# Decoder layer on eight cores: prologue order, DRAM copies of weight slabs in bf16, and the place of the output blocks in the seams

**Trace summary.** How to read it: one execution, slowest core, us unless ns; L and a number is a source line. 1 busy time by engine, 2 the same in 40 slices (tenths; PEclk the granted TensorE clock), 3 DMA queues, 4 the chain that set the end, 5 groups by cost and what they waited for, 6 DMA issues and landing times.

```text
span 2058.3 us, 32221 instructions; the slowest of 8 cores (2027.0 to 2058.3 us)
## 1 busy us (share of the span) xinstructions
PE 1488.9 (72%) x9873; PEld 787.8 (38%) x10050; DVE 1017.0 (49%) x1647; ACT 865.5 (42%) x1665; POOL 541.2 (26%) x736
## 2 busy tenths in 40 slices
PE   0569899585667888567667878937576888966685
PEld 0325555342323444343233444424332444434443
DVE  1517666373456687213125778513246677633233
ACT  1425665242135666332024666523324656532321
POOL 5102233221412244210001334423211324532311
PEclk9869999897888999888788999979888999988997
DMA  8463544576346444498985344697864444488886
GB/s 163 96 131 74 108 103 96 142 133 141 77 109 123 83 86 95 118 160 142 177 172 123 64 83 83 105 215 173 194 140 116 85 95 83 93 184 185 193 166 163
DMA packets 128997, 261.00 MB, mean 127 GB/s; under 512 B 14384, under 2 KB 87408, under 8 KB 110128
## 3 DMA queue, kind: packets, MB, share of 16 engines
q0 software_dynamic: 31552, 170.47, 47.4%
q1 hardware_dynamic: 97280, 88.47, 14.3%
HBM read 391.17 MB, written 38.24 MB: 209 GB/s over the span
## 4 chain that ended last, share of the span: by engine, by line
PE 37%; DMA 27%; DVE 13%; issue 11%; ACT 6%; SPq 3%; POOL 1%; DVEq 1%; ACTq 0%; another core or an unknown queue 0%; POOLq 0%
PE psb L102 30%; DMA ssm_s<-s_h0n 8%; DMA slab<-wcat 4%; DVE cacc L130 4%; PE psb L101 4%; PE psb L105 3%; SPq L152 3%; DMA slab<-cv 3%; DMA s_h0n<-sts 2%; DMA slab<-ck 2%; DVE t L120 2%; DMA A_bc<-alog 1%; ACT E L117 1%; DMA mk_p<-kvf 1%; DMA syd<-s_yd 1%
## 5 line engine op out<-in xcount | busy, mean ns | idle before, releaser
L102 PE MATMUL psb<-hT,slab 128*128 128x512 bf16 x2490 | 607.1, 393 | 49.7 <-DVE CBm L120 12.9
L102 PEld LDWEIGHTS psb<-hT,slab 128*128 128x128 bf16 x2560 | 251.5, 101 | 351.2 <-issue 97.0
L130 DVE SCALAR_TENSOR_TENSOR cacc<-cext,cwT,cacc 128x512 f32<-128x512 f32 x288 | 230.2, 809 | 30.3 <-POOL cext L133 8.1
L120 POOL TENSOR_TENSOR xdd<-xdt,ecd 128x512 bf16<-128x512 bf16 x64 | 69.1, 1080 | 380.7 <-DVE xdt L120 254.8
L152 POOL DMA_DIRECT2D slab<-wcat x146 | 82.5, 566 | 327.1 <-PE psb L102 271.6
L102 PE MATMUL psb<-slab,hT 128*128 128x512 bf16 x500 | 127.0, 402 | 32.5 <-DMA slab<-wcat 21.3
L130 DVE SCALAR_TENSOR_TENSOR MT<-E,CBm 128x512 bf16<-128x512 f32 x128 | 104.9, 830 | 92.2 <-ACT E L117 90.6
L117 ACT ACTIVATE gt<-psb 128x512 f32<-128x512 f32 x96 | 56.2, 596 | 222.5 <-PE psb L102 222.5
L102 PE MATMUL psb<-ysT,slab 128*128 128x512 bf16 x497 | 123.7, 407 | 12.7 <-DMA slab<-wcat 11.6
L120 DVE TENSOR_TENSOR s_h0n<-s_h0n,psb 128x512 f32<-128x512 f32 x64 | 43.0, 684 | 165.6 <-POOL s_h0n L120 104.8
L120 POOL TENSOR_TENSOR s_h0n<-s_h0n,s_cdg 128x512 f32<-128x512 f32 x64 | 67.7, 1065 | 151.2 <-ACT s_h0b L117 151.2
(11 more groups left out here) (312 smaller groups left out, 2754.7 us busy)
## 6 DMA issues: line engine op xcount, KB each, us to landing
slab<-wcat POOLq DMA_DIRECT2D x146, 1024.0 KB, 11.1
s_h0n<-sts SPq DMA_DIRECT2D x64, 256.0 KB, 5.7
ssm_s<-s_h0n SPq DMA_DIRECT2D x64, 256.0 KB, 6.2
xt<-xp SPq DMA_DIRECT2D x24, 512.0 KB, 9.2
slab<-ck POOLq DMA_DIRECT2D x8, 1024.0 KB, 15.5
slab<-cv POOLq DMA_DIRECT2D x8, 1024.0 KB, 17.2
spx<-stg SPq DMA_DIRECT2D x18, 256.0 KB, 3.3
xr<-xp SPq DMA_DIRECT2D x8, 512.0 KB, 13.2
```

The costliest lines, as they stand in the source:

```text
L102: return self.e.matmul(out, lhsT=lhsT, rhs=rhs, start=start, stop=stop)
L120: return Dry() if self.e is None else self.e.tensor_tensor(out=out, in0=in0, in1=in1, op=op)
L130: return Dry() if self.e is None else self.e.scalar_tensor_tensor(out=out, in0=in0, scalar=scalar, in1=in1, op0=op0, op1=op1)
```

**Starting point.**

| quantity | before |
|---|---|
| median of 3 runs (lowest to highest) | 2061.8 us (2056.53 to 2078.95) |
| profiled execution: its time, its span | 2059.82 us, 2058.3 us |
| spans of the cores | 2027.0 to 2058.3 us |
| granted TensorE clock, mean of the slowest core | 0.896 |
| busy: TensorE, VectorE, ScalarE, GpSimd | 1488.9, 1017.0, 865.5, 541.2 us |
| slab loads from `wcat`: number, size as bf16, median to landing | 146, 1024.0 KB, 11.1 us |
| HBM read, written | 391.17 MB, 38.24 MB |

**Reference program.**

```python
def _layer(x, hist_pool, hist_conv, h0, mem_k, mem_v, pos0, ...):
    h = _rmsnorm(x, norm_w)
    proj = jnp.einsum('bld,de->ble', h, w_in)          # 1024 -> 12320 columns
    u_pool, z_pool, z_ssd, xbc, dt_raw, q, z_att, gate_logits = jnp.split(proj, _split_points(), axis=-1)
    y_pool = _pool_mixer(pool_ext, pos0, w_pool_grp, pool_scale) * jax.nn.silu(z_pool)
    xbc_c = jax.nn.silu(_causal_dwconv(conv_ext, conv_w, conv_b))   # 4 taps, 3072 channels
    y_ssm, h_new = _ssd_scan(xs, dt, A, Bm, Cm, h0)                 # chunks of 128
    y_ssd = _rmsnorm(y_ssm * jax.nn.silu(z_ssd), ssd_norm_w)
    y_att = _mem_attention(q, mem_k, mem_v) * jax.nn.silu(z_att)
    merged = (gates[:, :, 0] * (y_pool @ w_pool_out)
              + gates[:, :, 1] * (y_ssd @ w_ssd_out)
              + gates[:, :, 2] * (y_att @ w_att_out))
    return x + merged @ w_out, pool_ext[:, -POOL_HIST:], conv_ext[:, -(CONV_WIDTH - 1):], h_new
# prompt: 2048 rows of 1024 per core, mem_k and mem_v = rmsnorm(mem) @ w_mem_k, @ w_mem_v (256 rows)
# sample: 16 sequences of 8 rows per core, with states and caches read from DRAM
# y_prompt, y_sample = final RMSNorm of x_out; pooling, conv and SSD states, mem_k, mem_v are outputs too
```

**Modification.** It has four parts. (1) The prologue: the first four chunks of x are loaded at once into four buffers (`xt` and `xr`), ahead of the parameters; one slab is loaded at the start and the next three after chunks 1 and 3 have landed; GpSimd takes the roots of the norms before it builds `SelR` and `lhsE`; ScalarE waits for the parameters after the norms instead of before them; values get their own f32 buffers `vf`; the sample rows of slab X0 get their own `stg2` and the rows of a BC slab go out in three transfers instead of six. (2) In each of tile 0's sixteen slots one merge slab (G00 to O1) is copied from DRAM to DRAM and cast from f32 to bf16 (`wb`); all merges and output blocks, those of tile 0 too, load these slabs from `wb`. (3) In the seams the output block j of the tile before follows convolution block j + 1 on TensorE and j + 2 on ScalarE. (4) In the seams GpSimd issues the load behind slab BC0 after the sixth convolution head, and no longer after the last output block's root. The diff, cut to its core:

```diff
@@ -210,6 +210,8 @@
+    wb_d = TT(nc.dram_tensor("wb", [16 * 128, 4096], BF16, kind="Internal"), 4096)
@@ -318,6 +320,13 @@
     k_bf = sb.alloc("k_bf", 2 * 1024, BF16)
+    sb.ptr = at_yp
+    vf = [sb.alloc("vf", 1024, F32)]
+    sb.ptr = at_yp + 4096
+    stg2 = [stg2, sb.alloc("stg2", 512, F32)]
+    sb.ptr = at_yp + 8192
+    vf.append(sb.alloc("vf", 1024, F32))
+    kv = [[kvf.a(mc * 1024 + cb * 512, [1, 512]) for mc in range(2) for cb in range(2)], [vf[mc].a(cb * 512, [1, 512]) for mc in range(2) for cb in range(2)]]
     hfin_at = at_ysT
@@ -362,8 +371,18 @@
             else:
-                e.dma(slabs[n % NSLAB].a(0), wcat_d.a(index * 128 * 4096, [1, 4096])).then_inc(*mark("slab%d_in" % (n % NSLAB), *key, by=16))
+                src, row = wcat_d, index
+                if key[0] != "M" and SLABS.index(key[0]) >= 18 and key[1] >= 0:
+                    src, row = wb_d, SLABS.index(key[0]) - 18
+                    e.wait_ge(*at("wb%d_out" % (row % 2), row))
+                e.dma(slabs[n % NSLAB].a(0), src.a(row * 128 * 4096, [1, 4096])).then_inc(*mark("slab%d_in" % (n % NSLAB), *key, by=16))
             loaded[0] = n + 1
+    def cast_slab(e, row):
+        if row >= 2:
+            e.wait_ge(*at("wb%d_out" % (row % 2), row - 2))
+        e.dma(wb_d.a(row * 128 * 4096, [1, 4096]), wcat_d.a((22 + row) * 128 * 4096, [1, 4096])).then_inc(*mark("wb%d_out" % (row % 2), row, by=16))
@@ -386,7 +405,7 @@
-        load_slabs(e, 1)
+        load_slabs(e, 0)
         e.dma(dtw.a(0, [32, 8], [1, 32]), bass.AP(w_dt_d.h, 0, [[32, 128], [128 * 32, 8], [1, 32]])).then_inc(*mark("dtw_in", by=16))
@@ -396,15 +415,21 @@
         e.memset(chist.a(0), 0.0).then_inc(*mark("const", "ident"))
-        load_slabs(e, NSLAB - 1)
         e.memset(ones_f.a(0), 1.0)
         e.memset(tri_p.a(0), 1.0)
-        e.memset(gt_p.a(0), 1.0)
+        e.memset(gt_p.a(0), 1.0).then_inc(*nxt())
+        e.wait_ge(*last())
+        e.asel(tri_p.a(0), tri_p.a(0), [[1, 128]], ALU.is_ge, 0.0, 0, -1)
+        e.asel(gt_p.a(0), gt_p.a(0), [[-1, 128]], ALU.is_gt, 0.0, 0, 1).then_inc(*mark("const", "tri"))
+        e.wait_ge(*at("xt1_in", 0, 1))
+        e.wait_ge(*at("xr1_in", 0, 3))
+        load_slabs(e, NSLAB - 1)
+        for j in range(4):
+            pool_root(e, 0, j)
+        pool_root(e, "s", 0)
         e.memset(SelR.a(0), 0.0)
...
         e.wait_ge(*last())
-        e.asel(tri_p.a(0), tri_p.a(0), [[1, 128]], ALU.is_ge, 0.0, 0, -1)
-        e.asel(gt_p.a(0), gt_p.a(0), [[-1, 128]], ALU.is_gt, 0.0, 0, 1)
         e.asel(lhsE.a(0, [128, 4], [1, 128]), lhsE.a(0, [128, 4], [1, 128]), [[-3, 4], [0, 128]], ALU.is_ge, 0.0, -96, 1).then_inc(*nxt())
@@ -458,15 +482,22 @@
+    def xt_of(n):
+        return xr[n - 2] if n in (2, 3) else xt[n % 2]
+    def xt_in(n):
+        return "xr%d_in" % (n - 2) if n in (2, 3) else "xt%d_in" % (n % 2)
     def sp_norm(e, who, j, src, row0):
         n = chunk_no(who, j)
-        if n >= 2:
-            e.wait_ge(*at("xn", *chunks[n - 2]))
-        e.dma(xt[n % 2].a(0), src.a(row0 * 1024, [1, 1024])).then_inc(*mark("xt%d_in" % (n % 2), who, j, by=16))
+        if n >= 4:
+            e.wait_ge(*at("xn", *chunks[n - 4 if n < 6 else n - 2]))
+        e.dma(xt_of(n).a(0), src.a(row0 * 1024, [1, 1024])).then_inc(*mark(xt_in(n), who, j, by=16))
...
         n = chunk_no(who, j)
-        e.wait_ge(*at("xt%d_in" % (n % 2), who, j))
+        e.wait_ge(*at(xt_in(n), who, j))
         if n >= 2:
@@ -558,10 +589,10 @@
                     if wi:
-                        e.wait_ge(*at("kv%d_out" % mc, 0))
-                        e.wait_ge(*at("kvb", 0, cb, mc))
+                        e.wait_ge(*at("xn", "mem", 1))
                     e.wait_ge(*filled(*key))
-                    e.act(kvf.a(mc * 1024 + cb * 512, [1, 512]), pf[bd.of(*key)].a(0), AF.Copy).then_inc(*free(*key))
+                    e.act(kv[wi][mc * 2 + cb], pf[bd.of(*key)].a(0), AF.Copy).then_inc(*free(*key))
         for mc in range(2):
@@ -573,14 +604,14 @@
                     e.cp((v_b if wi else k_bf).a(mc * 1024 + cb * 512, [1, 512]),
-                         kvf.a(mc * 1024 + cb * 512, [1, 512])).then_inc(*mark("kvb", wi, cb, mc))
+                         kv[wi][mc * 2 + cb]).then_inc(*mark("kvb", wi, cb, mc))
...
                     e.wait_ge(*freed("kv", wi, cb, mc))
-                e.dma(od.a(mc * 128 * 1024, [1, 1024]), kvf.a(mc * 1024, [1, 1024])).then_inc(*mark("kv%d_out" % mc, wi, by=16))
+                e.dma(od.a(mc * 128 * 1024, [1, 1024]), vf[mc].a(0) if wi else kvf.a(mc * 1024, [1, 1024])).then_inc(*mark("kv%d_out" % mc, wi, by=16))
@@ -1073,6 +1104,9 @@
                 e.wait_ge(*at("xn", "mem", 1))
+                e.wait_ge(*at("kv0_out", 1))
+                if g >= 2:
+                    e.wait_ge(*at("rowsX_out", "X0"))
                 if g == 3:
@@ -1087,6 +1121,10 @@
             e.wait_ge(*filled("kTt", 1))
+        else:
+            e.wait_ge(*at("kv1_out", 1))
+            e.wait_ge(*at("kvb", 1, 1, 1))
         e.wait_ge(*filled(*key))
@@ -1202,19 +1240,18 @@
             pe_dt(e, t)
-        for j in range(4):
+        for n in range(8 if new else 4):
             if new:
-                pe_conv(e, t, j)
-                if j == 1:
+                pe_conv(e, t, n)
+                if n == 1:
                     pe_cumsum(e, t)
-            if old:
-                pe_out(e, t - 1, j)
+                if n == 3 and t == 0:
+                    pe_ride(e, "BC0")
+            if old and (n < 4 if not new else 1 <= n < 5):
+                pe_out(e, t - 1, n - 1 if new else n)
         if not new:
             return
-        if t == 0:
-            pe_ride(e, "BC0")
-        for n in range(4, 8):
-            pe_conv(e, t, n)
         if t == 0:
@@ -1238,22 +1275,19 @@
             act_softplus(e, t)
-        for j in range(4):
+        for n in range(8 if new else 4):
             if new:
-                if j == 3:
-                    act_silu(e, t, 0)
-                act_tap3(e, t, j)
-                if j == 1:
+                if n >= 3:
+                    act_silu(e, t, n - 3)
+                act_tap3(e, t, n)
+                if n == 1:
                     act_cumsum(e, t)
-            if old:
-                act_out(e, t - 1, j)
+                if n == 3 and t == 0:
+                    act_ride(e, "BC0")
+            if old and (n < 4 if not new else 2 <= n < 6):
+                act_out(e, t - 1, n - 2 if new else n)
         if not new:
             return
-        if t == 0:
-            act_ride(e, "BC0")
-        for n in range(4, 8):
-            act_silu(e, t, n - 3)
-            act_tap3(e, t, n)
         if t == 0:
@@ -1280,42 +1314,21 @@
             dve_dt(e, t)
-        if old:
-            dve_out(e, t - 1, 0)
         if new:
             dve_nav(e, t)
-            dve_taps(e, t, 0)
-        if old:
-            dve_out_ms(e, t - 1, 0)
-            dve_out(e, t - 1, 1)
-        if new:
-            dve_split(e, t)
-        if old:
-            dve_out_norm(e, t - 1, 0)
-            dve_out_ms(e, t - 1, 1)
-        if new:
-            dve_taps(e, t, 1)
-        if old:
-            dve_out(e, t - 1, 2)
-            dve_out_norm(e, t - 1, 1)
-        if new:
-            dve_taps(e, t, 2)
-        if old:
-            dve_out_ms(e, t - 1, 2)
-            dve_out(e, t - 1, 3)
-            dve_out_norm(e, t - 1, 2)
-        if new:
-            dve_taps(e, t, 3)
-        if old:
-            dve_out_ms(e, t - 1, 3)
-        if new:
-            dve_taps(e, t, 4)
-        if old:
-            dve_out_norm(e, t - 1, 3)
+        for n in range(8 if new else 6):
+            if new:
+                dve_taps(e, t, n)
+                if n == 0:
+                    dve_split(e, t)
+            if old and n < 4:
+                dve_out(e, t - 1, n)
+            if old and 1 <= n < 5:
+                dve_out_ms(e, t - 1, n - 1)
+            if old and 2 <= n < 6:
+                dve_out_norm(e, t - 1, n - 2)
         if not new:
             return
-        for n in range(5, 8):
-            dve_taps(e, t, n)
         if t == 0:
@@ -1332,22 +1345,18 @@
             sample_done(e, t - 1)
-        for j in range(4):
+        for n in range(8 if new else 6):
             if new:
-                pool_chead(e, t, j)
-            if old:
-                pool_out(e, t - 1, j)
+                pool_chead(e, t, n)
+                if n == 5:
+                    next_slab(e, "BC0", t)
+            if old and 2 <= n < 6:
+                pool_out(e, t - 1, n - 2)
         if old:
-            if new:
-                next_slab(e, "BC0", t)
             for cb in range(2):
...
             return
-        for n in range(4, 8):
-            pool_chead(e, t, n)
-        if not old:
-            next_slab(e, "BC0", t)
         next_slab(e, "X0", t)
@@ -1578,6 +1587,8 @@
             pool_hsd(e, t, s + 1)
+        if t == 0:
+            cast_slab(e, s)
         if j == 0:
@@ -2008,30 +2019,31 @@
```

(36 more changed lines are left out.)

**Effect.** Run time went down by 3.2%.

| quantity | before | after |
|---|---|---|
| median (lowest to highest) | 2062.53 us (2056.53 to 2078.95, 4 runs) | 1996.94 us (1986.1 to 2070.43, 4 runs) |
| spans of the cores in the profiled execution | 2027.0 to 2058.3 us | 1953.8 to 1988.6 us |
| HBM read, written | 391.17, 38.24 MB | 351.32, 55.02 MB |

The ratio to the kernel before is 0.9675, with a 95% interval of 0.9633 to 0.9716: the change takes about 67 us off, worked out as 0.0325 of 2062.53 us. (In the highest run of after, 2070.43 us, the cores of one die ran at a lower granted clock, 0.83 to 0.84 against 0.90 and more; such runs stay in every median here, 1990.35 us for after without it, and enter no ratio.)

A forecast was written before the change was run, and what follows sets the result against it. The bound was taken to differ by stage, with the prologue a chain of transfers, not arithmetic. Prologue, seams, merges and casts summed as 2061.8 - 40 - 12 - 20 + 10 = 1999.8, about 2000 us, range 1962 to 2038 us.

The forecast's parts named there:

- counted 20 us of kernel time: Merges: bf16 slab loads, 160 us less transfer, were to take 20 us off the kernel.
- The first number: Merges: reading half the bytes saves an estimated 2.5 us on each of 64 loads.
- The second number: Merges: 20 us of kernel time gained, as TensorE waited for slabs only 65.8 us in the whole span.
- counted at 10 us: Tile 0's slots: casts add 96 us of transfer, mostly hidden by requests four slabs ahead; 10 us charged.
- counted at 40 us: Prologue: waits of 24.27, 11.03 and 21.13 us leave the chain, 56 us in all, of which 40 us come back.
- counted at 12 us: Seams: earlier load behind BC0 and convolution block ahead of first output block give 4 us in each of three.
- The rival on record: Tile 0's slots: slow DRAM copies delay slabs, 160 us in all, ending near 2150 us; slower by over 1%: chance 0.05.

**Why the forecast of the time was right and its terms were not.**

**The main cause.** The kernel got 67 us faster (ratio 0.9675) because its merges load the weights from a bf16 copy in DRAM, made once by sixteen casting copies while tile 0's slots run. With all casts left out and the weights loaded as f32, but prologue and seams as changed, it took 2057.86 us, ratio 0.9948. With only two casts made and every merge slab loaded as bf16 from these two, it took 1935.7 us, ratio 0.9409. The three parts by ratios of 2062.53 us: the bf16 loads, with two casts already paid, give 111 us (0.9948 - 0.9409), the other fourteen casts take back 55 us (0.9675 - 0.9409), and everything else gives 11 us, 1 to 20 us by its interval. 111 - 55 + 11 = 67.

**The merges: the mechanism was right and the size far off.** The prediction said that reading half the bytes saves 2.5 us of transfer on each load, and counted 20 us of kernel time, because TensorE waited for slabs for only 65.8 us in the whole span. The first number held. GpSimd's queue kept the DMA engines busy for 47.4% of 2058.3 us before; over its 162 loads that is 6.0 us of all sixteen engines for each. With two casts it is 40.7% of 1934.5 us, 787 us, for 70 bf16 loads and 94 transfers that read f32, which leaves (787 - 94 x 6.0) / 70 = 3.2 us for a bf16 load, 2.8 us less. The second number failed: the merges of tiles 1 to 3 gave 29, 28 and 33 us (medians of the eight cores, as all lengths of stretches here). TensorE's own waits for weight slabs in tile 1's merge fell from 34.0 to 7.7 us on one core, so that merge alone used up what the forecast gave to all. The error was to discount a wait total over the span instead of reading it in the stretch, here a merge, where the DMA share stood at 0.89. In the merge of tile 3 the direct slab wait was small (5.3 us in the largest group before) and 33 us were still gained; there the sample states share the engines, and TensorE's wait for `s_h0b`, which is copied from the states that are loaded, fell from 22.9 to 12.3 us, and over the whole span of core 0 from 73.5 to 36.9 us. The rest of these 33 us was not followed to single waits. A slab wait in a profile is not all that a busy transfer path costs.

**The casts: counted at 10 us, cost 41 us in the slots of tile 0 and about 11 us in its merge.** The forecast held that they hide, since a weight slab's load is requested four slabs ahead. That step is right as far as it goes: slab loads landed after 19.0 instead of 9.4 us, and TensorE waited 1.7 us for them. The step that failed is that slabs were the only transfers looked at. With the DMA share at 0.85 instead of 0.45, the 256 KB write of a staging buffer landed after 9.3 instead of 2.3 us; ScalarE waited 42.8 instead of 5.9 us for it, and TensorE waited 36.1 us (28.7 + 7.4) for what ScalarE did behind it. The rest of the 43 us on that core goes with the clock: the slots had the full granted clock before and 0.93 in the mean after, at 1.2 GHz for 34 us around three of these waits, and 1499 matmuls took 135 instead of 130 ns each, some 7 us by an estimate from busy times and counts (202.40 us for 1499, 194.33 us for 1493). With two casts only, the write took 2.4 us and the slots 213.4 us instead of 253.5. Tile 0's merge took 180.3 us with two casts and 191.5 with sixteen, because the last such write ends in it: ScalarE waited 15.0 us for it and TensorE 11.4 us for ScalarE, which used up what bf16 gave there. The price of one cast was undersized as well: (45.5% of 1988.6 us - 787 us) / 14 = 8.4 us of all sixteen engines, not 6.0. The kernel that made all casts and used none gives the same against the one without casts: (53.6% of 2108.5 us - 48.4% of 2051.6 us) / 16 = 8.6 us.

Beside these three prices stands the Trainium skill, page DMA: Bandwidth & Descriptors, section Where 436 GB/s comes from, which gives about 358 GB/s as a core's share of HBM bandwidth. As an estimate from that page, reading 2.1 MB takes 5.9 us, reading 1.05 MB 2.9 us, and a copy that reads 2.1 and writes 1.05 MB to DRAM 8.8 us if both directions count; the measured 6.0, 3.2 and 8.4 us agree within 0.4 us.

**What remains open of the slots.** A second staging buffer removed the wait for that write and left the slots at 256.7 us: the wait went over to the rows written from the next single buffer (34.7 us). Leaving out the write of the memory's values shortened the stretch ahead of the slots by 13 us and lengthened the slots by 9.5 us. That the casts cause the 41 us is shown, by leaving them out (slots 213.5 us) and by making them without using them (ratio 1.0251, slots 262.2 us). Whether they cost it through the small writes alone, which more buffers would cure, or through the sum of transfers that tile 0 has to push through, is not settled; a kernel with both staging tiles doubled was not tried.

**The prologue: counted at 40 us, gave 3 us.** The forecast took three waits off the chain, for the parameters, for the rows of the staging buffer and for the write of the keys. The first did go, and the first dt matmul came 16 us earlier. What failed is the assumption that nothing would move into their places. GpSimd, which works in order, had built its selection tables by 30 us, ahead of the first root at 33.83 us; put behind the roots, they held the first convolution heads until 64.83 us. This is read from the chain; no run put them back. The wait of 11.03 us for rows of the staging buffer became one of 8.82 us for another write of it. And the wait of 21.13 us for the keys' write became one of 27.72 us for the values' write. The forecast named that write and gave it no time of its own. Without it the stretch from the first dt matmul to the first attention scores fell by 13 us, not by 28, and tile 0's slots took most of that back.

**The seams: counted at 12 us, gave 22 us.** The order with a convolution block ahead of the first output block gives about half: with the four seam functions put back the seams took 10.5 us more. The other half came from the lighter slab loads: without them the seams took 10.4 us more. The earlier issue of the load behind the first slab, counted as the source of the gain, shows none on the chain: TensorE's longest slab wait in tile 1's seam is 6.9 us before and after.

**Why the sum held.** The forecast was 2000 us, the measured time is 1996.94 us. By the stretches it had 40 + 12 + 20 - 10 = 62 us of gain, and the traces have 3 + 22 + 90 - 43 = 72 (the ratio gives 67). An overestimate of 37 us in the prologue and an undersized price of the casts by 33 us cancelled an underestimate of 70 us in the merges. The direction was argued rightly; the agreement to 3 us is luck. The rival on record was that copies from DRAM to DRAM run several times slower than loads and delay each slab of tile 0, 10 us in each slot and 160 us in all. It had the right place, but one copy cost 1.4 times a load (8.4 against 6.0 us), TensorE waited 1.7 us for the delayed slabs, and the slots lost 41 us.

**What to carry to other kernels.**

Read a wait in the stretch where its resource is saturated, and ask what else shares it: halving the bytes of the weight slabs paid 90 us in three merges where the slab waits of the whole span were 66 us. Before bulk copies are put into a stage with spare DMA time, look for the small transfers that an in-order engine waits for, such as a single staging buffer; they have less slack than loads requested four ahead, though doubling one buffer alone only moved the wait. In a prologue, list for every in-order engine what was done in the time that is being removed, since that work must go somewhere.

**What the runs showed of the hardware that I had not expected.**

A copy from DRAM to DRAM that casts 2.1 MB to 1.05 MB took 8.4 us of all sixteen engines, against 6.0 us for the same read cast into SBUF and 3.2 us for a bf16 load of the same slab. And a 256 KB write from another queue went from 2.3 to 9.3 us to landing, with waits of up to 16.0 us for it in the slots, when the DMA share rose from 0.45 to 0.85.
